# Moving the first pooling product and the first roundings of the output weights from the mix stage into the end of attention

**Profiler page.** One profiled execution on the slowest core, in us unless ns is written; L12 is line 12 of the kernel. 1 busy time (PEld: TensorE's weight loads), 2 busy tenths in 40 slices (PEclk: granted clock), 3 DMA queues, 4 the chain that ended last, 5 costly groups with the idle time before them and its releaser, 6 DMA issues. The chain is left out here.

```text
span 1283.3 us, 21786 instructions
## 1 busy us (share of the span) xinstructions
PE 1173.1 (91%) x7334; PEld 1054.7 (82%) x7334; DVE 901.8 (70%) x1440; ACT 706.6 (55%) x1328; POOL 405.4 (32%) x534
## 2 busy tenths in 40 slices
PE   5999998899999999989999935999999999999980
PEld 5999997788888888877888725999999999999970
DVE  7655543678888778784455784777777777777777
ACT  4222222666776777672222233767666666676765
POOL 2322210166651000002333243333344434333346
PEclk9999999999999999989999966999999999999995
DMA  8244476833221003037554626888788888888748
GB/s 310 88 161 161 144 258 209 259 103 124 72 87 55 24 21 124 10 113 214 186 178 153 234 110 202 260 276 277 252 285 270 277 273 284 280 265 266 245 146 321
DMA packets 161597, 243.15 MB, mean 189 GB/s; under 512 B 13280, under 2 KB 123456, under 8 KB 161536
## 3 DMA queue, kind: packets, MB, share of 16 engines
q1 hardware_dynamic: 151456, 206.97, 48.2%
q0 software_dynamic: 10080, 35.40, 10.0%
HBM read 180.16 MB, written 62.18 MB: 189 GB/s over the span
## 5 line engine op out<-in xcount | busy, mean ns | idle before, releaser
L2400 PE MATMUL ps_gate_up<-xT_hi_lo,w_hi 128*128 128x384 f32 x889 | 259.2, 355 | 0.0
L2401 PE MATMUL ps_gate_up<-xT_hi_lo,w_lo 128*128 128x192 f32 x889 | 222.7, 251 | 0.0
L2401 PEld LDWEIGHTS ps_gate_up<-xT_hi_lo,w_lo 128*128 128x128 f32 x889 | 169.4, 191 | 0.6
L2400 PEld LDWEIGHTS ps_gate_up<-xT_hi_lo,w_hi 128*128 128x128 f32 x889 | 167.3, 188 | 0.7
L2282 DVE TENSOR_TENSOR w_lo<-w_raw,w_hi 128x2048 fp32r<-128x2048 f32 x63 | 143.9, 2284 | 0.0
L1010 DVE TENSOR_REDUCE neg_max<-ps_scores 128x1 f32<-128x1024 f32 (+1 forms) x80 | 97.8, 1222 | 49.2 <-PE ps_scores L76 49.1
L2077 POOL TENSOR_TENSOR d_wait_carrier<-d_zero 128x1 f32<-128x1 f32 x79 | 40.4, 511 | 263.3 <-PE ps_xT L2390 143.9
L909 ACT ACTIVATE pT_hi<-ps_probsT 128x512 fp32r<-128x512 f32 x160 | 88.1, 598 | 57.0 <-PE ps_probsT L1150 55.3
L2205 ACT ACTIVATE w_hi<-w_raw 128x2048 fp32r<-128x2048 f32 x62 | 118.4, 1909 | 0.0
L921 ACT ACTIVATE probs<-ps_scores,neg_max 128x512 f32<-128x512 f32 x160 | 109.0, 696 | 13.7 <-DVE neg_max L1010 10.8
L1018 DVE TENSOR_TENSOR pT_lo<-ps_probsT,pT_hi 128x512 fp32r<-128x512 f32 x160 | 102.2, 679 | 3.4 <-ACT pT_hi L909 3.4
(11 more groups left out here) (335 smaller groups left out, 3224.8 us busy)
## 6 DMA issues: line engine op xcount, KB each, us to landing
w_raw<-in_w_down SPq DMA_DIRECT2D x32, 1024.0 KB, 6.6
hen_windows_then_w_o_raw<-in_w_gate SPq DMA_DIRECT2D x16, 1024.0 KB, 5.0
hen_windows_then_w_o_raw<-in_w_up SPq DMA_DIRECT2D x16, 1024.0 KB, 5.2
w_raw<-in_w_gate SPq DMA_DIRECT2D x16, 1024.0 KB, 11.3
w_raw<-in_w_up SPq DMA_DIRECT2D x16, 1024.0 KB, 10.3
scratch_x<-x SPq DMA_DIRECT2D x24, 512.0 KB, 2.7
scratch_v<-v_out SPq DMA_DIRECT2D x12, 512.0 KB, 5.7
v_hi_lo<-scratch_v SPq DMA_DIRECT2D x8, 768.0 KB, 5.5
```

The source lines that it names most:

```text
L2400: nc.tensor.matmul(ps[:, 0:2 * N], w_hi[chunk][:, at], xT[:, k, :], start=k == 0, stop=False)
L2401: nc.tensor.matmul(ps[:, 0:N], w_lo[chunk][:, at], xT[:, k, 0:N], start=False, stop=False)
```

**Starting point.**

| what | value |
|---|---|
| time, median of 3 runs (lowest to highest) | 1284.82 us (1283.35 to 1285.16) |
| the profiled execution: its own time, its span | 1285.12 us, 1283.3 us |
| TensorE busy over the span | 1173.1 us, 91% |
| VectorE, ScalarE, GpSimd busy | 70%, 55%, 32% |
| granted TensorE clock at 562 to 566 us, 568 to 574 us, 578 to 588 us | 1.00, 0.50, 1.00 |
| mean busy share of the DMA engines at 564 to 566, 572 to 574, 584 to 586 us | 0.29, 1.01, 1.04 |

**Computes.**

```python
x = _layer_norm(x, ln_in_g, ln_in_b)
proj = jnp.einsum('bsd,df->bsf', x, w_in)
# d: window mean of u minus u, for windows 2, 4, 8, 16 (one per group of 128)
y = jnp.einsum('bsgc,gcd->bsgd', d, w_pool)
pool_out = y.reshape(b, s, POOL_DIM) * pool_scale
attn_out = _mla(...)                      # 8 heads, softmax, 64 values per head
mix = jnp.einsum('bsm,md->bsd', jnp.concatenate([pool_out, attn_out], axis=-1), w_o)
x = _layer_norm(DEEPNORM_ALPHA * x + mix, ln1_g, ln1_b)
x = _layer_norm(DEEPNORM_ALPHA * x + _expert_choice_ffn(x, w_router, w_gate, w_up, w_down), ln2_g, ln2_b)
```

**Change tried.** The scaling of the pooling weights moves to GpSimd in attention, the first pooling product to the end of TensorE's attention program, and the rounding of the first two slices of `w_o` to ScalarE in attention's last pair, after steps 10 and 14 of 20. For this the first pair of `w_o` slices is rounded into a buffer that held the first keys, and two PSUM banks are kept for transposes in the first three stages and for the gate and up products in the last, where the stages had allocated their own. In the mix stage VectorE makes the low part of the first slice by halves, with the pooled correction between them, and the first half of TensorE's first slice waits for the first of them alone.

```diff
@@ attention, gpsimd
             pool.wait_ge(d_stored, 16 * loads)
+            pool.wait_ge(late.consts_loaded, 32)
+            pool.tensor_tensor(late.w_pool, late.w_pool, late.pool_scale, ALU.mult).then_inc(late.wp_scaled, 1)
@@ attention, scalar
+            def round_output_weights(k):
+                act.wait_ge(k_done, 3 * PAIRS)
+                act.wait_ge(late.w_loaded[k], 16)
+                act.activation(handed.first_keys[:, k * D:(k + 1) * D], late.shared[:, k * D:(k + 1) * D], ACT.Copy).then_inc(late.w_hi_done, 1)
...
+                    if last and n in (first_step[3], first_step[4]):
+                        round_output_weights((first_step[3], first_step[4]).index(n))
@@ attention, tensor
+            def pool_product():
+                pe.wait_ge(late.wp_scaled, 1)
+                pe.wait_ge(late.d_loaded, 16)
+                pe.wait_ge(t_lo_done, HALVES * PAIRS)
+                for g in range(4):
+                    last = nc.tensor.matmul(ps_t[0][:, g * P:(g + 1) * P], late.w_pool[:, g, :], late.first_d[:, g, :], start=True, stop=True)
+                last.then_inc(late.pool_done, 1)
...
                 outputs(i, UNITS - 1)
+                if last:
+                    pool_product()
@@ Kept
+        self.first_keys = m.sb("x0T_hi0_then_first_keys_then_w_hi0", [P, KD * 2 * P], F32R)
+        self.ps_pair = m.ps("ps_turns_then_gate_up", (P, D))
@@ ExpertWeights
-        self.hi = [m.sb(f"w_hi{c}", [P, self.CHUNK], F32R) for c in range(self.EARLY)]
+        self.hi = [late.first_keys] + [m.sb(f"w_hi{c}", [P, self.CHUNK], F32R) for c in range(1, self.EARLY)]
@@ mix, scalar
-            for k in range(KD):
+            round_pool(0, 0)
+            for k in range(2, KD):
                 act.wait_ge(w_loaded[k], 16)
                 act.activation(w_hi[k], w_raw[k], ACT.Copy).then_inc(w_hi_done, 1)
-                if k == 0:
-                    round_pool(0, 0)
-                elif k == 3:
+                if k == 3:
                     round_attention(0, 0)
@@ mix, vector
-            dve.wait_ge(consts_loaded, 32)
-            nc.vector.tensor_tensor(w_pool, w_pool, pool_scale, ALU.mult).then_inc(wp_scaled, 1)
             for k in range(KD):
                 dve.wait_ge(w_hi_done, k + 1)
+                if k == 0:
+                    nc.vector.tensor_tensor(w_lo[0][:, 0:512], w_raw[0][:, 0:512], f32(w_hi[0][:, 0:512]), ALU.subtract).then_inc(first_half_lo, 1)
+                    rest_pool(0, 0)
+                    nc.vector.tensor_tensor(w_lo[0][:, 512:D], w_raw[0][:, 512:D], f32(w_hi[0][:, 512:D]), ALU.subtract).then_inc(w_lo_done, 1)
+                    continue
                 nc.vector.tensor_tensor(w_lo[k], w_raw[k], f32(w_hi[k]), ALU.subtract).then_inc(w_lo_done, 1)
-                if k == 0:
-                    rest_pool(0, 0)
-                elif k == 3:
+                if k == 3:
                     scale_attention(0, 0)
                     rest_attention(0, 0)
@@ mix, tensor
-                    if first:
+                    if first and n:
                         pe.wait_ge(w_lo_done, n + 1)
                     for h in range(2):
+                        if first and n == 0:
+                            pe.wait_ge(w_lo_done if h else first_half_lo, 1)
...
                     if isinstance(s, int) and s == 0:
-                        pe.wait_ge(wp_scaled, 1)
-                        pool_product(0, 0)
                         pe.wait_ge(pool_lo_done, 1)
```

More of the change, by code:

```diff
@@ L120, in phase_project @@
         uT, u_stored = late.uT, late.u_stored
-        ps_tr = [m.ps(f"ps_transpose{b}") for b in range(2)]
+        ps_tr = [late.ps_pair[:, b * 512:(b + 1) * 512] for b in range(2)]
         ps_lat = [m.ps(f"ps_lat{b}") for b in range(2)]
@@ L723, in phase_attention @@
         ps_s = [m.ps(f"ps_scores{s}", (P, 1024)) for s in range(2)]
-        ps_t = [m.ps(f"ps_probsT{s}") for s in range(2)]
+        ps_t = [late.ps_pair[:, s * BLK:(s + 1) * BLK] for s in range(2)]
         ps_k = [ps_s[0][:, 0:BLK], ps_s[0][:, BLK:2 * BLK], ps_s[1][:, 0:BLK]]
@@ L1230, in __init__ @@
         self.consts_loaded, self.d_loaded = m.sem("w_pool_loaded"), m.sem("first_d_loaded")
+        self.wp_scaled, self.pool_done, self.w_hi_done = m.sem("w_pool_scaled"), m.sem("pool_product_done"), m.sem("w_o_hi_done")
         self.v_stored = [m.sem(f"v_stored{s}") for s in range(2)]
+        self.ps_pair = m.ps("ps_turns_then_gate_up", (P, D))
         self.done_with = []
 class AttentionStart:
-    def __init__(self, m):
-        self.first_keys = m.sb("x0T_hi0_then_first_keys", [P, KD * 2 * P], F32R)
+    def __init__(self, m, late):
+        self.first_keys = late.first_keys
         self.w_hi, self.w_lo = m.sb("w_in_hi_then_latents", [P, KD, IN_DIM], F32R), m.sb("w_in_lo_then_latents", [P, KD, IN_DIM], F32R)
@@ L1336, in phase_mix @@
         w_lo = [experts.lo[k // 2][:, k % 2 * D:(k % 2 + 1) * D] for k in range(KD)]
-        w_pool, pool_scale = late.w_pool, late.pool_scale
+        w_pool = late.w_pool
         d = [late.first_d, m.sb("d1", [P, 4, P])[:, :, :]]
@@ L1364, in phase_mix @@
         ps_mix = [m.ps(f"ps_mix{s}", (P, D)) for s in range(2)]
-        ps_t = [m.ps(f"ps_x1T{s}") for s in range(2)]
+        ps_t = [late.ps_pair[:, s * 512:(s + 1) * 512] for s in range(2)]
         ps_r, ps_a = m.ps("ps_router"), m.ps("ps_affinity")
-        consts_loaded, ln_loaded, filled = late.consts_loaded, m.sem("c_ln_loaded"), m.sem("c_filled")
-        wp_scaled = m.sem("c_wp_scaled")
+        ln_loaded, filled = m.sem("c_ln_loaded"), m.sem("c_filled")
+        first_half_lo = m.sem("c_first_half_lo")
         d_loaded = [late.d_loaded, m.sem("c_d_loaded1")]
-        pool_done = m.sem("c_pool_done")
+        pool_done = late.pool_done
         w_loaded = late.w_loaded + [m.sem(f"c_w_loaded{k}") for k in range(4, KD)]
-        w_hi_done, w_lo_done = m.sem("c_w_hi_done"), m.sem("c_w_lo_done")
+        w_hi_done, w_lo_done = late.w_hi_done, m.sem("c_w_lo_done")
         mix_loaded = [m.sem(f"c_mix_loaded{s}") for s in range(2)]
@@ L2022, in phase_experts @@
         carrier, zero = m.sb("d_wait_carrier", [P, 1]), m.sb("d_zero", [P, 1])
-        ps_gu, ps_xx = m.ps("ps_gate_up", (P, D)), m.ps("ps_xT", (P, D))
+        ps_gu, ps_xx = late.ps_pair, m.ps("ps_xT", (P, D))
         ps_g, ps_u = ps_gu[:, 0:D // 2], ps_gu[:, D // 2:D]
@@ L2533, in build @@
         with ExitStack() as both:
-            handed = AttentionStart(Scope(nc, both))
+            handed = AttentionStart(Scope(nc, both), late)
             if "A" in phases:
```

**After the run.** Change in run time: +0.31%.

The changed kernel took 1289.77 us (median of 9 runs, 1287.48 to 1291.08), the kernel before 1285.16 us in the same rounds (median of 9, 1282.98 to 1287.02). The ratio is 1.0031, with a 95% interval of 1.0021 to 1.0041: slower by 0.2 to 0.4%. The profiled span went from 1283.3 to 1286.6 us.

A forecast was written before the change was run, and what follows sets the result against it. It took transfers, with the DMA engines full, to hold TensorE after the mix stage's start. The terms, 1284.8 - 1.9 + 1.9 + about 0.1, meant no change; it predicted 1284.7 us, range 1282.2 to 1287.0.

The forecast's parts named there:

- The first projection matmul of the mix stage would come 1.9 us sooner: Mix stage start: without scaling, pooling product and two weight roundings, the first matmul starts near 566.6 instead of 568.58.
- The 1.9 us would come back as a wait for the second pooling product's input: Mix stage: first-half slices end at most 1.9 us sooner, then wait that much longer for the same transfer at 578.50.
- the next wait: Mix stage, second tile's correction waiting for router weights until 586.56: nothing of the 1.9 us gain would be left.
- The strongest way to slower: After the 578.50 wait: lower clock makes 24 passes some 4.8 us later, about 2 hidden, giving 1287.6; slower had chance 0.11.
- the sum: Whole kernel: 1284.8 - 1.9 + 1.9 + about 0.1 us, meaning no change; the same time had chance 0.74.

**Why the prediction was wrong.**

- **The first projection matmul of the mix stage would come 1.9 us sooner, by taking weight roundings and the pooling product out of the stage's start: right.** It stands 1.50 us behind the stage's first work, against 3.47 before. The subtraction of which half was to stay ahead of it took 1.23 us before; its first half takes 0.68.
- **The 1.9 us would come back as a wait for the second pooling product's input: right in kind, small in size.** The slices before that wait ended 3.7 us sooner and not 1.9 at most, because the clock was up earlier (0.90 at 570 to 572 us, where it had been 0.50 from 568 to 574). The wait grew by 2.58 us, from 1.33 to 3.91, and the product began 1.1 us sooner. At the next wait nothing was left: the second tile's correction waited for the router weights until 21.56 us behind the stage's first work, against 21.45 before.
- **The strongest way to slower, a clock that drops in the longer wait: it happened and cost nothing.** The granted clock was 0.50 at 578 to 580 us, and the pooling product took 2.08 us for 1.16, but the wait for the router weights hid it: TensorE still stood 1.36 us there, for 2.18 before. The expert stage began 0.9 us sooner than before. That is no more than executions differ by: with nothing moved but the experts' streamed rows and tiles behind them, the unchanged mix stage took 216.3 us in place of 217.9.
- **The step that failed is the sum.** It added what lies between 565 and 587 us and let the rest of the span cancel, because no operation of the expert stage had changed. But the diff also gives the experts' first rounded weight buffer another place in SBUF, and the prediction put no price on that. It measured +0.23 us in each expert, 28.93 for 28.70, or 3.35 us over 15 repeats. From the first turning of rows to the end it was 4.2 us; the other 0.8 lies in the last expert, where TensorE waited 0.4 us for VectorE. That wait is no part of the price: it also stands in the kernel with all operands shifted by 64 bytes, where an expert takes 28.70, and not in the one with the buffer alone moved.
- **The main cause of the slower time is the place of the kept buffer, shown three ways.** With the buffer alone moved, and no work moved, the kernel was slower by 0.40% (0.27 to 0.52%) and an expert took 28.93 us. With the change less the buffer and the two roundings into it, it was level (ratio 1.0001, 0.9990 to 1.0011) at 28.70. With the whole change and the buffer started 64 bytes further on, at 45376 instead of 45312, it was level too (1.0005, 0.9995 to 1.0015), again at 28.70. The mix stage, which keeps the first `w_o` slices in that buffer, shows the same: a tile took 13.92 us in the two kernels with the start at 45312 and 13.86 in the other two and before.
- **Most of the loss shows on passes whose operands the diff leaves in place.** The high-part passes of gate and up (rounded weights times the turned rows) from the three unmoved buffers went from 355 to 360 ns, those from the moved buffer only to 356, with no idle time before them and the granted clock at 1.00 from 800 to 1200 us. It is a slower pace of TensorE and no wait, so neither the waits nor the idle column names it; the means do, and so does the distance of one expert from the next.
- **The moved work by itself is worth nothing measurable**, as predicted: the two kernels that keep it, or most of it, without the bad start have ratios whose intervals hold 1.
- **Open:** which operands must agree, and whether modulo 128 or 256 bytes. With all operands shifted by 64 bytes an expert took 28.70 us, so a start at 0 modulo 128 is not slow in itself. With the streamed rows alone shifted by 64 bytes it took 28.83, mostly in the down products, which do not read these rows but whose own operand had moved by 128.

**What to carry to other kernels.**

Moving a buffer can slow the passes that read it and those that follow, even where no instruction changes: list the new start of each operand of the longest stage, and if one differs from its neighbours modulo 128 or 256 bytes, align it before timing. When a total moves and no wait explains it, compare the repeat of the longest loop in both traces and then the mean ns of equal groups; here 5 ns in 355, in passes that no line of the diff names, were the larger part of the loss. And work taken off a start that is followed by a wait for transfers can come back in that wait, as it did here.

**What the runs showed of the hardware.**

TensorE's pace in dense float32r passes depended here on where in a partition the operands start. With one of four weight buffers at 0 modulo 128 bytes and TensorE's other large operands at 64, passes of 384 columns took 360 ns instead of 355, and an expert 28.93 us instead of 28.70; with all at 0, or all at 64, 28.70. The slower pace holds on in passes whose own operands are all as before: of the eight groups of gate and up passes the last four read nothing that moved, and they took 2.30 to 2.31 us instead of 2.27 to 2.28. The Trainium skill, on the page "SBUF — State Buffer", in the section "Operand start alignment", asks of an operand's start that it be a multiple of the element size, and says that this is about legality and not about speed. All starts here meet that, 45312 as well as 45376, and the runs show a different pace with each.
